# Window attention by blocks of token columns, and an overflow unit that spreads 64 places over the whole array

## The diff under test

- The tokens are taken into the kernel, and written out of it, in another order: the left 32 columns of all four rows, then the right 32. Tables of positions and masks follow that order.
- Branch A computes in four blocks of 16 columns. The outer two blocks (0 and 3) meet 128 keys each, the inner two all 256; per head the score tile is 128 x 384 in place of 128 x 512, and softmax, turns (three in place of four) and pv go by it. The query columns of a tile and the results are laid by block with two copies in place of one. The biases are read from a DRAM table with a pitch of 32, by 6 transfers per pair of heads in place of 8.
- The overflow unit holds 64 places twice: the lower and the upper half of the array have the same 64 tokens and each takes one half of the 512 hidden columns. The list of overflow units goes by steps of 64 tokens, three per expert.
- The first weights of the program arrive in two loads of 256 columns each, GpSimd's load of constants waits for the first, and three matmuls on constants stand before the first turns.
- The first expert product waits for the first half of xgT, and in its middle for the second.

```diff
+STEPS = 3
+N_THR = N_EXP * STEPS
 SLOT = 4096
 RING = 6
-RPB = 15 * 31
-RPB_C = 31
+RPB_R, RPB_C = 15, 31
+ROWS = T // GRID_W
+Q_COLS = 16
+TABLE_C = 32
+TABLE = RPB_R * TABLE_C
+A_KEYS = 3 * P
...
+def token_order():
+
+    return np.arange(T).reshape(ROWS, TT, GRID_W // TT).transpose(1, 0, 2).reshape(-1)
+
+
+def block_tokens(b):
+
+    return token_order().reshape(TT, ROWS, 2, Q_COLS)[b // 2, :, b % 2, :].reshape(-1)
...
+    keys = order.reshape(TT, P)
+    outer = np.concatenate([ok[block_tokens(0)][:, keys[0]], ok[block_tokens(3)][:, keys[1]]])
+    inner = ok[np.concatenate([block_tokens(1), block_tokens(2)])][:, order]
...
+    c[:, C_THR:C_THR + N_THR] = np.tile(CAP * (1 + np.arange(STEPS)), N_EXP)
+    c[:, C_EIDX:C_EIDX + N_THR] = np.repeat(np.arange(N_EXP), STEPS)
...
+                def load_blocks(b, hh, heads, tile, tiles):
+                    at = (l * A_HEADS + 2 * pair + hh) * TABLE + 7 * TABLE_C + 15 + tile * GRID_W // TT - Q_COLS * b
+                    src = copies[:, bass.ds(at, (heads - 1) * TABLE + (tiles - 1) * GRID_W // TT + P)]
+                    src = bass.AP(tensor=src.tensor, offset=src.offset,
+                                  ap=[[DEPTH * A_HEADS * TABLE + 63, ROWS * Q_COLS], [TABLE, heads],
+                                      [GRID_W // TT, tiles], [1, P]])
+                    p0 = 64 if b >= 2 else 0
+                    cols = slice(0, P) if tiles == 1 else slice(P, A_KEYS)
+                    dst = biasA[pair][p0:p0 + 64, hh:hh + heads, cols].rearrange("p h (c k) -> p h c k", k=P)
+                    sp.dma_start(dst, src).then_inc(S["bias_in"], 16)
+
+                for b in (0, 3):
+                    load_blocks(b, 0, 2, b // 2, 1)
+                for b in (1, 2):
+                    for hh in range(2):
+                        load_blocks(b, hh, 1, 0, 2)
...
+            sp.dma_start(table[0, 0:DEPTH * A_HEADS * TABLE - TABLE_C].rearrange("(r c) -> r c", c=TABLE_C),
+                         bass.AP(tensor=na_rpb.tensor, offset=0,
+                                 ap=[[RPB_C, DEPTH * A_HEADS * RPB_R - 1], [1, TABLE_C]])).then_inc(S["table_in"], 16)
             for n in range(4):
-                load(n, 0)
+                if n == 0:
+
+                    for half, signal in enumerate((S["first_in"], landed[0])):
+                        cols = slice(T * half, T * half + T)
+                        sp.dma_start(ring_view(0, KD, 512)[:, :, cols],
+                                     w_in[0, :, cols].rearrange("(k p) n -> p k n", p=P)).then_inc(signal, 16)
+                else:
+                    load(n, 0)
                 if 1 <= n <= DEPTH:
 
                     at = n - 1
-                    sp.dma_start(copies[:, at * A_HEADS * RPB:(at + 1) * A_HEADS * RPB],
-                                 na_rpb[at].rearrange("h a b -> (h a b)").partition_broadcast(GRID_W)
-                                 ).then_inc(S["copies_in"], 16)
+                    sp.wait_ge(S["table_in"], 16)
+                    for r in (2 * at, 2 * at + 1):
+                        written = table[0, 0:DEPTH * A_HEADS * TABLE - TABLE_C]
+                        sp.dma_start(copies[Q_COLS * r:Q_COLS * r + Q_COLS, Q_COLS * r:][:, 0:written.shape[0]],
+                                     written.partition_broadcast(Q_COLS)).then_inc(S["copies_in"], 16)
...
             pool.wait_ge(S["setup_v"], 4)
+            pool.wait_ge(S["first_in"], 16)
             nc.gpsimd.tensor_tensor(unused_p, eps1, eps1, ALU.add)
             pool.dma_start(cb[:, :], consts[:, C_KEEP:C_ALL]).then_inc(S["cb_in"], 16)
...
+                if l == 0:
+                    for _ in range(3):
+                        pe.matmul(bank[6][:, 0:T], ident, cf[:, 0:T], start=True, stop=True)
                 turn_x(l)
...
+                        def block_scores(tile):
+
+                            for m in range(2):
+                                rows = slice(m * DH, m * DH + DH)
+                                pe.matmul(bank[2 + m][:, P:A_KEYS], q_of["A"][rows, tile, DH:3 * DH],
+                                          k_of["A"][rows, tile, :], start=True, stop=True)
+                            for hp, b in enumerate((0, 3)):
+                                for m in range(2):
+                                    rows = slice(m * DH, m * DH + DH)
+                                    last = pe.matmul(bank[2 + m][hp * DH:hp * DH + DH, 0:P],
+                                                     q_of["A"][rows, tile, b * DH:b * DH + DH],
+                                                     k_of["A"][rows, tile, hp * P:hp * P + P], start=True, stop=True)
+                                    if hp == 1:
+                                        last.then_inc(S["score_pe"], 1)
...
+                            if br == "A":
+                                for at in range(0, A_KEYS, P):
+                                    last = pe.transpose(o[:, at:at + P], probA[:, slot_p, at:at + P], ident)
+                                last.then_inc(S["turn_pe"], 1)
+                                continue
...
-                                    last = pe.matmul(o[m * DH:m * DH + DH, 0:T], v_of["A"][:, kt, hd * DH:hd * DH + DH],
-                                                     probT[hd % 4][:, kt, :], start=(kt == 0), stop=(kt == TT - 1))
+                                    pe.matmul(o[m * DH:m * DH + DH, DH:3 * DH], v_of["A"][:, kt, hd * DH:hd * DH + DH],
+                                              turnedA[hd % 4][:, P + kt * P:2 * P + kt * P], start=(kt == 0), stop=(kt == TT - 1))
+                            for hp, b in enumerate((0, 3)):
+                                for m in range(2):
+                                    hd = 2 * n + m
+                                    last = pe.matmul(o[m * DH:m * DH + DH, b * DH:b * DH + DH],
+                                                     v_of["A"][:, hp, hd * DH:hd * DH + DH],
+                                                     turnedA[hd % 4][:, hp * DH:hp * DH + DH], start=True, stop=True)
...
-                def hidden(which, u):
+                def hidden(which, u, rows_out=None):
 
                     w = tiles_of(u, which, KD)
                     o = bank[4 + which]
                     for k in range(KD):
+                        if rows_out is not None and k % 4 == 0:
+                            pe.wait_ge(S["m_xgT_v"], rows_out * 2 + l * 2 + k // 4 + 1)
                         if u is None:
-                            last = pe.matmul(o[:, :], xgT[:, k, :], w[0][:, k, :], start=(k == 0), stop=(k == KD - 1))
+                            for i in range(2):
+                                part = w[0][:, k, :].rearrange("p (d f) -> p d f", f=KF)[:, :, 2 * i:2 * i + 2]
+                                last = pe.matmul(o[i * CAP:i * CAP + CAP, 0:T], xgT[:, k, i * CAP:i * CAP + CAP], part,
+                                                 start=(k == 0), stop=(k == KD - 1))
                         else:
                             for i in range(2):
...
-                        for f in range(KF):
+                        for f in range(2 if u is None else KF):
                             if u is None:
-                                last = pe.matmul(bank[6 + dh][:, :], hT[:, f, :], w[0][:, f, dh * 512:dh * 512 + 512],
-                                                 start=(f == 0), stop=(f == KF - 1))
+                                for i in range(2):
+                                    last = pe.matmul(bank[6 + dh][i * CAP:i * CAP + CAP, :], hT[:, f, i * CAP:i * CAP + CAP],
+                                                     w[0][:, 2 * i + f, dh * 512:dh * 512 + 512],
+                                                     start=(f == 0), stop=(f == 1))
...
                 def unit(r, u):
 
-                    pe.wait_ge(S["m_xgT_v"], r * 2 + l * 2 + 2)
                     if u == 0:
                         pe.wait_ge(S["pos_v"], l + 1)
                     else:
                         pe.wait_ge(S["m_hid_v"], r)
-                    hidden(0, u)
+                    hidden(0, u, r)
                     if u != 0:
                         put_back()
                     hidden(1, u)
...
+                if l == 0 and n == 0 and half == 0:
+                    act.wait_ge(S["first_in"], 16)
+                elif half == 0 and (n == 0 or l == 0 and n == 1 or n >= N_UNITS or UNITS[n][3] != UNITS[n - 1][3]):
                     act.wait_ge(landed[i], (l * USES[i] + NTH[at] + 1) * 16)
...
+                            for hb in range(2):
+                                by_block = "p i (c h r q) -> p (i c) h r q"
+                                to = q_of["A"][:, 2 * i:2 * i + 2, :].rearrange(by_block, c=TT, h=2, r=ROWS)[:, :, hb]
+                                at = o2.rearrange("p i (c r h q) -> p (i c) h r q", c=TT, h=2, r=ROWS)[:, :, hb]
+                                last = nc.scalar.activation(to, at, ACT.Copy)
```

(82 more changed lines are left out.)

100 lines of the change are left out of this document (43 added, 57 removed).

## The computation

```python
DEPTH, SEQ, D_MODEL, GRID_W = 2, 256, 1024, 64      # 256 tokens = 4 rows of 64 columns
NA_HEADS, NA_WIN_C, HEAD_DIM = 8, 16, 64
N_EXPERTS, TOP_K, D_FF_EXPERT = 16, 2, 512

def layer(h):
    xn = rmsnorm(h, norm_mix)
    qa, ka, va, qb, kb, vb, qc, kc, vc, ga, gb, gc = split(xn @ w_in)
    # A: a query sees the keys of all 4 rows in a window of 16 columns around its own,
    #    with a learned bias by the offset in rows and columns
    ya = softmax(qa @ ka.T * scale + rpb[drow, dcol], masked to the window) @ va
    yb = differential_attention(qb, kb, vb)          # all keys
    yc = dilated_mixture(qc, kc, vc)                 # distances and dilations by token number
    h = h + (sig(ga) * (ya @ w_pa) + sig(gb) * (yb @ w_pb) + sig(gc) * (yc @ w_pc)) @ w_o
    xf = rmsnorm(h, norm_ffn)
    for e in range(N_EXPERTS):                       # combine: top-1 group, top-2 in it
        h += combine[:, e:e+1] * ((silu(xf @ w1[e]) * (xf @ w3[e])) @ w2[e])
    return h
# out = rmsnorm(h, norm_final)
```

## Where the time went without the edit

| | |
|---|---|
| median of 3 runs | 1130.83 us (1130.15 to 1131.99) |
| the profiled execution, its own time | 1129.7 us |
| span of its trace | 1127.5 us |
| granted TensorE clock, mean | 0.999 |
| TensorE matmuls busy | 1092.5 us, 97% |
| TensorE weight loads busy | 780.0 us, 69% |
| VectorE busy | 553.2 us, 49% |
| ScalarE busy | 371.4 us, 33% |
| GpSimd busy | 111.7 us, 10% |
| moved by DMA | 306.60 MB, mean 272 GB/s |

### Profiler output for the unedited kernel

How to read it: one execution, slowest core, us unless ns; L and a number is a source line. 1 busy time by engine, 2 the same in 40 slices (tenths; PEclk the granted TensorE clock), 3 DMA queues, 4 the chain that set the end, 5 groups by cost and what they waited for, 6 DMA issues and landing times.

```text
span 1127.5 us, 17047 instructions
## 1 busy us (share of the span) xinstructions
PE 1092.5 (97%) x6839; PEld 780.0 (69%) x6839; DVE 553.2 (49%) x1016; ACT 371.4 (33%) x710; POOL 111.7 (10%) x93
## 2 busy tenths in 40 slices
PE   5999999999999999999999999999999999999997
PEld 5988889999964444444569988899999744444443
DVE  4486876444563333332264778674435533333333
ACT  5465554323431111111154655633234411111112
POOL 2142230010000000000023322210100000000000
PEclk9999999999999999999999999999999999999999
DMA  9894333337669999999768542343376789999991
GB/s 307 236 343 150 133 130 113 112 113 262 284 277 397 428 430 426 427 426 428 286 204 262 169 150 93 136 147 112 101 252 262 320 344 428 428 428 425 427 428 54
DMA packets 80270, 306.60 MB, mean 272 GB/s; under 512 B 20560, under 2 KB 30880, under 8 KB 67392
## 3 DMA queue, kind: packets, MB, share of 16 engines
q1 hardware_dynamic: 78624, 303.31, 69.1%
q0 software_dynamic: 992, 1.16, 0.6%
q10 hardware_dynamic: 576, 1.05, 0.3%
HBM read 304.87 MB, written 2.95 MB: 273 GB/s over the span
## 4 chain that ended last, share of the span: by engine, by line
PE 87%; DVE 6%; ACT 3%; issue 2%; DMA 1%; SPq 0%; DVEq 0%; ACTq 0%
PE bank L718 29%; PE bank L965 20%; PE bank L993 10%; PE bank L941 6%; PE bank L871 6%; PE bank L892 3%; PE bank L802 2%; PE bank L1007 1%; PE bank L897 1%; PE bank L962 1%; PE bank L1009 1%; DMA ring<-in_w_in 1%; ACT w_hi L1103 1%; DVE sm L1457 1%; PE bank L773 1%
## 5 line engine op out<-in xcount | busy, mean ns | idle before, releaser
L1378 DVE TENSOR_TENSOR w_lo<-ring,w_hi 128x1024 fp32r<-128x1024 f32 x148 | 185.6, 1271 | 173.9 <-ACT w_hi L1103 173.1
L718 PE MATMUL bank<-xn_hi,w_hi 128*128 128x256 f32 x832 | 210.9, 291 | 3.7 <-ACT w_hi L1103 3.3
L1103 ACT ACTIVATE w_hi<-ring 128x1024 fp32r<-128x1024 f32 x148 | 154.0, 1055 | 159.6 <-PE bank L718 145.8
L718 PE MATMUL bank<-xn_lo,w_hi 128*128 128x256 f32 x832 | 205.5, 284 | 0.0
L965 PE MATMUL bank<-ring,zone_p 128*64 128x512 f32 x640 | 183.6, 594 | 0.0
L718 PEld LDWEIGHTS bank<-xn_hi,w_hi 128*128 128x128 f32 x832 | 160.2, 193 | 10.0 <-ACT w_hi L1103 3.7
L718 PEld LDWEIGHTS bank<-xn_lo,w_hi 128*128 128x128 f32 x832 | 160.6, 193 | 0.2
L965 PE MATMUL bank<-early,zone_p 128*64 128x512 f32 x384 | 126.8, 594 | 1.6 <-DVE zone_p L1625 1.6
L965 PEld LDWEIGHTS bank<-ring,zone_p 128*64 128x64 f32 x640 | 57.2, 137 | 89.3 <-issue 89.3
L718 PE MATMUL bank<-xn_hi,w_lo 128*128 128x256 f32 x832 | 117.5, 284 | 0.0
L718 PEld LDWEIGHTS bank<-xn_hi,w_lo 128*128 128x128 f32 x832 | 108.1, 193 | 0.0
(11 more groups left out here) (239 smaller groups left out, 1539.9 us busy)
## 6 DMA issues: line engine op xcount, KB each, us to landing
ring<-in_w SPq DMA_DIRECT2D x62, 2048.0 KB, 18.5
early<-in_w SPq DMA_DIRECT2D x37, 2048.0 KB, 18.2
ring<-in_w_in SPq DMA_DIRECT2D x32, 2048.0 KB, 8.7
ring<-in_w_o SPq DMA_DIRECT2D x8, 1024.0 KB, 8.2
ring<-in_w_pa SPq DMA_DIRECT2D x2, 2048.0 KB, 7.8
ring<-in_w_pb SPq DMA_DIRECT2D x2, 2048.0 KB, 7.7
zone_b<-copies SPq DMA_DIRECT2D x48, 64.0 KB, 2.9
ring<-in_w_pc SPq DMA_DIRECT2D x2, 1024.0 KB, 4.9
```

The lines of the kernel that those rows point to most:

```text
L718: last = pe.matmul(o, lhs, rhs, start=(first and k == ks[0] and w is w_h and x_ is xn_hi3), stop=(done and low == 1 and k == ks[-1]))
L1103: nc.scalar.activation(part_of(w_hi, n, half), weights_of(n, half), ACT.Copy).then_inc(S["hi_s"], 1)
L1378: V.tensor_tensor(part_of(w_lo, n, half), weights_of(n, half), part_of(w_hi, n, half).bitcast(F32), ALU.subtract).then_inc(S["lo_v"], 1)
```

## Timing with the edit

The kernel needs nearly the same time, 0.26% more.

The changed kernel takes 1133.56 us (median of 16 runs, 1132.3 to 1135.22) against 1130.65 us for the kernel before (16 runs, 1128.46 to 1132.13): a ratio of 1.0026, 95% interval 1.0018 to 1.0033. It is slower by about 3 us, where 20 us less was forecast.

The account below looks back on a forecast made before the run. The prediction took TensorE to set the time nearly everywhere; savings of 10.5 (overflow unit), 5.5 (branch A), 2.8 (start) and 0.8 us (half of xgT) sum to 19.6 us, so 1111 us, range 1104 to 1119.

Parts of the forecast that it names:

- The prediction's own way to the other side: Busy expert over 128 tokens, two shortened units cost 5 us; branch A saves nothing, start little: 1134 us; slower 0.03.
- Overflow unit: Layer 0's one unit: three products lose about 3.5, 3.4 and 3.4 us, turns some 0.3; 10.5 us less.
- the weights arrived in time: Overflow unit: weights, asked for during the last pair, should still arrive in time; no time counted.
- Branch A: Per pair of heads, turns lose 0.3 us, scores and pv together 0.4; 0.7 for each of eight pairs, 5.5 us.
- The start: Before and during the first unit product: 1.3 us from a half load, 1.5 us from an earlier clock rise.
- a half load that lands sooner: First product's wait for weights until 16.62 us shortens by 1.3 us, limited by xn and in-order ScalarE.
- an earlier clock: First product's matmuls take 0.42 us at the low clock; an earlier rise saves 1.5 us.
- First expert product: Starting on half of xgT gives about 0.4 us a layer, 0.8 us.

## Review

### Why the prediction was wrong

**The main cause: x and the output went to four of sixteen DMA engines.** The new token order makes each load of x and each store of the output a block of 4 token rows x 32 tokens, the 4 outermost. While they move, the DMA share (the mean busy share of the 16 engines) is 0.25 to 0.26 at 96 to 104 GB/s, where the kernel before had 1.03 to 1.05 at 383 to 403. At the start this puts the first product of x and w_in (the first unit product) at 25.54 us in place of 16.62, at the end it makes 14.5 us from the first store's issue out of 5.1: 18.3 us together, more than all that the change saves. With x and output moved by one transfer for each token row, same bytes and same scattered rows, the kernel took 1120.4 us in place of 1133.6; with x alone that way, 1125.7 us. The kernel before with only its six transfers put in the new order took 1235.2 us, of which 80.6 us are three extra overflow units, since its tables no longer fitted its tokens; the rest is 23 us over its own time, with the share of 0.26 at its end.

The Trainium skill, in DMA: Bandwidth & Descriptors, under "Why a DMA increments its semaphore by 16 and not by 1", says that the number of engines of a transfer is the largest number up to 16 that divides the outermost dimension of both its sides. By that rule 4 rows against 128 partitions give 4 engines, and 32 tokens give 16: the traces agree, with shares of 0.25 and 1.02 while x is loaded.

**The step that failed.** The prediction added up what the change takes from TensorE, 19.6 us, and never asked what the new token order does to the loads of x and the stores of the output. They stand on the path: the first product can't start before x is there, and nothing runs beside the last stores. The sum held no term for them, which put 18.3 us at nothing. The prediction's own way to the other side was two overflow units in place of one and narrow matmuls that save nothing, for 1134 us. That is next to the measured 1133.6 us by coincidence: one unit remained, and the narrow matmuls did save time.

**Overflow unit: right, a little smaller.** One unit remained in layer 0. Forecast 10.5 us less, measured 9.64: the three products fell from 7.06, 6.87 and 6.88 us to 3.62, 3.77 and 3.61, which is 9.8 us, and the turns gave 0.2. Against that the gather and the put-back in the unit took 0.2 us each more than before (1.98 in place of 1.78 us, and 2.04 in place of 1.84). TensorE had no wait between these steps, so the weights arrived in time.

**Branch A: right in kind, with a forecast half as large again as what came.** Forecast 0.7 us for each pair of heads and 5.5 in all (eight times 0.7 is 5.6); measured 0.48 for a step (9.00 to 8.52 us) and 1.9 and 1.8 us for the two layers, 3.7 in all. Turns fell by a quarter as forecast (1.18 to 0.96 us for the pair), pv from 1.01 to 0.82, and scores only from 1.06 to 1.01. Of the scores, the inner blocks kept half the matmuls and took 0.63 us, and the outer blocks' eight narrow ones took 0.38.

**The start: the two loads are worth something, but not to the kernel as it is.** Forecast 1.3 us by a half load that lands sooner, and 1.5 by an earlier clock. With x by row, one load in place of two, and GpSimd's constants no longer waiting for the first, cost 2.8 us (1123.2 against 1120.4), so the gain exists; in the changed kernel it lay behind x. Of the clock 0.8 us came: the first 192 unit matmuls took 24.79 us in place of 25.60. The forecast of 1.5 was more than there was to win, as the same 192 take 24.28 us in layer 1.

**The three matmuls on constants were given no cost, and they have one.** They stand for raising the clock, but in the chain of waits they are 2.86 us between the constants and the turns of x. With x by row the turns start 2.06 us after VectorE begins to scale x (10.13 and 12.19 us), in the kernel before 0.93 us (8.71 and 9.64 us): about 1.1 us lost there, and by the same reading 0.6 us in the changed kernel (18.64 and 20.17 us). These are estimates from the rows, and no run left the three out. Together with x and the constants, which come later by eight issues, they are why the first unit product starts at 17.44 us with x by row and not before 16.62.

**First expert product: right in kind, with a forecast of half the wait.** Forecast 0.4 us for each layer. TensorE waited 0.77 us between gather and product before, and goes on at once after in both layers. In layer 0 a routing stretch longer by 0.6 us hides most of it; in layer 1 the stretch is 1.04 us shorter, of which 0.26 come from the routing.

**The size.** Putting back the two transfers' 8.9 and 9.4 us gives 1133.6 - 18.3 = 1115.3 us, an estimate from the trace's stretches for the rest of the change alone. That is 15.4 us under the kernel before, where 19.6 were forecast: the terms that the sum had are too large by a quarter, and the one that it lacked is larger than all of them came to. The best kernel that ran here, with x and output by token row and the table in two transfers, took 1119.5 us.

### What to carry to other kernels

When a change permutes the order in which data enters or leaves, read the dimensions of every transfer that it touches, and look at the outermost one first: here loads in blocks of 4 x 32 scattered tokens had a DMA share of 0.25, where loads of 128 or of 32 neighbouring rows had about 1. The transfers at the two ends of this program had nothing to hide behind, so they belong in the forecast. Cutting such a transfer into several mends the share but costs issues on the same path: eight loads took 3.65 us to issue and sixteen stores 7.57, and with the stores the share came only to 0.51. And work that is put in to raise the clock has a cost of its own where the next step waits for the engine.

### What the runs showed of the hardware

- A transfer written as 4 x 32 neighbouring rows ran at the full share of 1.01; only rows that lie apart kept the 4 outermost and showed 0.25 to 0.26.
- With x by row, a transfer of 239 rows of 128 bytes held back the next two issues on its queue: they took 3.86 us, against 1.14 with the same rows sent as 224 and 15. By the rule of the Trainium skill, in DMA: Bandwidth & Descriptors, under "Why a DMA increments its semaphore by 16 and not by 1", 239, which is prime, gives one engine, and 224 gives 16; the longer issues agree.
- The first unit matmuls after the three on constants ran fast only for a moment: with x by row and the table in two transfers TensorE stood idle for 2.17 us before them, the first four then took 0.38, 0.28, 0.28 and 0.29 us, and the next ones 0.41 us, with a granted clock of 0.50 from 19 to 21 us, the lower of its two levels (1.2 GHz). With the table in one transfer it had been idle for 2.40 us, and the first took 0.54 us and the next 0.42. The column of the granted clock is not enough by itself at the start: in the kernel before it reads 1.00 from 16 to 20 us, while the first unit matmuls took 0.41 and 0.42 us there too.
